# Half of the attention gate's modulation computed as VectorE dot products during the input projection, and the last TensorE modulation tiles moved by eight steps

**Profile.** One profiled execution on the slowest core, in us unless ns is written; L12 is line 12 of the kernel. 1 busy time (PEld: TensorE's weight loads), 2 busy tenths in 40 slices (PEclk: granted clock), 3 DMA queues, 4 the chain that ended last, 5 costly groups with the idle time before them and its releaser, 6 DMA issues.

```text
span 1796.4 us, 22651 instructions
## 1 busy us (share of the span) xinstructions
PE 1763.2 (98%) x9499; PEld 1526.4 (85%) x9499; DVE 947.0 (53%) x1276; ACT 659.8 (37%) x952; POOL 125.9 (7%) x172
## 2 busy tenths in 40 slices
PE   5999999999999999999999999999999999999998
PEld 4667666677778879999999999999999988888886
DVE  5554578633657677356656633333333455555554
ACT  3422354443464344222222222222222344454542
POOL 1001045420300010000000000000000000000000
PEclk9999999999999999999999999999999999999999
DMA  9988777775322242345454443433333333333331
GB/s 395 349 331 318 299 270 273 294 265 228 114 104 94 104 177 117 118 172 203 167 207 188 182 147 117 140 118 124 135 117 140 119 124 134 117 138 121 121 113 71
DMA packets 47046, 317.37 MB, mean 177 GB/s; under 512 B 5433, under 2 KB 7665, under 8 KB 10017
## 3 DMA queue, kind: packets, MB, share of 16 engines
q1 hardware_dynamic: 44592, 305.35, 45.4%
q0 software_dynamic: 2288, 10.56, 1.8%
q10 hardware_dynamic: 64, 0.02, 0.0%
HBM read 310.52 MB, written 5.39 MB: 176 GB/s over the span
## 4 chain that ended last, share of the span: by engine, by line
PE 93%; DVE 3%; DMA 2%; ACT 1%; issue 0%; POOL 0%; SPq 0%; DVEq 0%; POOLq 0%; ACTq 0%
PE ps L1158 41%; PE ps L934 7%; PE ps L936 7%; PE ps L935 7%; PE ps L828 7%; PE ps L829 7%; PE ps L827 7%; PE ps L806 3%; DMA raw<-in_weights 2%; PE ps L1048 1%; PE ps L1071 1%; DVE wlo L1224 1%; PE ps L1106 1%; PE ps L894 1%; PE ps L896 1%; PE ps L895 1%
## 5 line engine op out<-in xcount | busy, mean ns | idle before, releaser
L1224 DVE TENSOR_TENSOR wlo<-raw,whi 128x1024 fp32r<-128x1024 f32 x376 | 459.8, 1236 | 692.6 <-ACT whi L460 692.1
L460 ACT ACTIVATE whi<-raw 128x1024 fp32r<-128x1024 f32 x376 | 392.3, 1058 | 829.7 <-PE ps L1158 507.0
L1158 PE MATMUL ps<-h_hi,whi 128*128 128x384 f32 x1408 | 471.4, 335 | 0.5 <-DVE h_lo L1303 0.5
L1158 PE MATMUL ps<-h_hi,wlo 128*128 128x384 f32 x1408 | 470.4, 334 | 0.0
L1158 PE MATMUL ps<-h_lo,whi 128*128 128x384 f32 x1408 | 470.3, 334 | 0.0
L1158 PEld LDWEIGHTS ps<-h_hi,whi 128*128 128x128 f32 x1408 | 264.3, 188 | 0.7 <-issue 0.7
L1158 PEld LDWEIGHTS ps<-h_lo,whi 128*128 128x128 f32 x1408 | 264.3, 188 | 0.0
L1158 PEld LDWEIGHTS ps<-h_hi,wlo 128*128 128x128 f32 x1408 | 264.3, 188 | 0.0
L934 PE MATMUL ps<-whi,h_hi 128*128 128x512 f32 x624 | 259.8, 416 | 0.2 <-DVE wlo L1224 0.2
L936 PE MATMUL ps<-wlo,h_hi 128*128 128x512 f32 x624 | 244.5, 392 | 0.0
L935 PE MATMUL ps<-whi,h_lo 128*128 128x512 f32 x624 | 243.6, 390 | 0.0
(11 more groups left out here) (257 smaller groups left out, 1363.6 us busy)
## 6 DMA issues: line engine op xcount, KB each, us to landing
raw<-in_weights SPq DMA_DIRECT2D x278, 1024.0 KB, 4.9
raw_x<-in_weights SPq DMA_DIRECT2D x6, 1024.0 KB, 18.5
xT<-in_x_t SPq DMA_DIRECT2D x4, 768.0 KB, 7.0
out<-x_sb SPq DMA_DIRECT2D x6, 512.0 KB, 2.7
x_sb<-in_x_sample POOLq DMA_DIRECT2D x1, 2048.0 KB, 11.0
sbc<-silu_rows POOLq DMA_DIRECT2D x1, 2048.0 KB, 8.2
gw<-in_lru_gate_w SPq DMA_DIRECT2D x4, 256.0 KB, 3.3
out<-U POOLq DMA_DIRECT2D x4, 256.0 KB, 5.6
```

What stands on the lines that cost most here:

```text
L460: nc.scalar.activation(whi[:, 2 * (g % RING) + b], raw_of(t)[:, HK * b:HK * b + HK].rearrange("p k n -> p (k n)"), ACT.Copy).then_inc(w_hi, 1)
L1158: return nc.tensor.matmul(ps[bank][:, 0:T], w[:, k % KH * P:(k % KH + 1) * P], xs[:, k, :], start=first, stop=last)
L1224: V.tensor_tensor(wlo[:, 2 * SLOT[t] + b], raw_of(t)[:, HK * b:HK * b + HK].rearrange("p k n -> p (k n)"), whi[:, 2 * (g % RING) + b].bitc ...
```

**Timings so far.**

| quantity | value |
|---|---|
| time, median of 3 runs | 1798.86 us (1798.84 to 1799.16) |
| the profiled execution's own time | 1798.27 us |
| span of the profile | 1796.4 us |
| TensorE busy (PE) | 1763.2 us, 98% |
| VectorE busy (DVE) | 947.0 us, 53% |
| ScalarE busy (ACT) | 659.8 us, 37% |
| GpSimd busy (POOL) | 125.9 us, 7% |
| TensorE in the chain that ended last | 93% |
| granted TensorE clock, mean | 0.999 |

**Reference program.**

```python
def layer(x, cond, l, mixer):
    mod = (silu(cond) @ w_mod[l] + b_mod[l])[:, None, :]      # w_mod: 2048 x 12288
    sh_m, sc_m, g_m, sh_f, sc_f, g_f = split(mod, 6)          # six vectors of 2048 per condition
    h = rmsnorm(x, norm_g[l, 0]) * (1.0 + sc_m) + sh_m
    m, ctx_out = mixer(h @ w_in[l], l)                        # w_in: 2048 x 5120; four kinds of mixer heads
    x = x + g_m * rmsnorm(m @ w_out[l], norm_g[l, 1])         # g_m is first needed here
    h = rmsnorm(x, norm_g[l, 2]) * (1.0 + sc_f) + sh_f
    a, g = split(h @ w_ffn_in[l], 2)
    x = x + g_f * rmsnorm((silu(g) * a) @ w_ffn_out[l], norm_g[l, 3])
    return x, ctx_out
```

**Modification.** The first eight of the sixteen 128-column blocks of `g_m` leave TensorE: two groups of four modulation tiles drop out of `MOD_K0`. For each of the eight blocks a transposed tile of `w_mod` (128 x 2048) is loaded instead, and VectorE multiplies it with the broadcast condition rows and accumulates, once for each of the two conditions. The work of a block is cut into two parts: four instructions of 512 elements and two of 1024. The sixteen parts stand in slots between the gaps of steps 28 to 34 (two slots in each step, three in steps 31 and 33). Steps 28 to 35 hold no modulation tiles on TensorE; the eight tiles that stood last now stand in steps 36 to 39. The broadcast rows (`sbm`) are four loads from the DRAM copy of the conditions, issued by GpSimd, and the cache load `kvD` moves to another address and to a later place in GpSimd's program. ScalarE waits for the end of the dots before it evicts the output of the ninth column block, which overwrites the rows.

```diff
--- before.py
+++ after.py
@@ -56,10 +56,20 @@
 STEPS = IN_STEPS + OUT_N * KG
 
 FINE = 4
-MOD_K0 = [16, 0, 18, 2] + [4 * j for j in [5, 1, 6, 2, 7, 3] + list(range(8, 20))]
+MOD_K0 = [16, 0, 18, 2] + [4 * j for j in [5, 1, 6, 2, 7, 3] + list(range(10, 20))]
 MOD_W = [2] * FINE + [4] * (len(MOD_K0) - FINE)
 MOD_ENDS = [sum(MOD_W[:m + 1]) for m in range(len(MOD_W))]
 GATE_F = 4
+
+DOTS = 8
+DOT_FIRST = EARLY * KG + 12
+DOT_SLOTS = {x: c for c, x in enumerate(3 * s + j for s in range(DOT_FIRST, DOT_FIRST + 7)
+                                        for j in range(0 if s in (DOT_FIRST + 3, DOT_FIRST + 5) else 1, 3))}
+
+
+def dot_tiles(s):
+
+    return [DOT_SLOTS[x] // 2 for x in range(3 * s, 3 * s + 3) if x in DOT_SLOTS and DOT_SLOTS[x] % 2 == 0]
 
 
 def mod_keys(m):
@@ -87,7 +97,9 @@
         return 0, []
     if s < EARLY:
         return FINE + s - 2, [0, 1, 2, 3]
-    m, first = 4 + s // 2, s % 2 * 2
+    if DOT_FIRST <= s < DOT_FIRST + 8:
+        return 0, []
+    m, first = 4 + (s if s < DOT_FIRST else s - 8) // 2, s % 2 * 2
     return (m, [first, first + 1]) if m < len(MOD_K0) else (0, [])
 
 
@@ -96,7 +108,7 @@
     plan = mod_keys(0) + mod_keys(1) + [step_key(0)] + mod_keys(2) + mod_keys(3) + [step_key(1)]
     for s in range(2, STEPS):
         m, kgs = mod_tiles(s)
-        plan += [("mod", m, kg) for kg in kgs] + [step_key(s)]
+        plan += [("mod", m, kg) for kg in kgs] + [step_key(s)] + [("dot", j, 0) for j in dot_tiles(s)]
     for f in range(FK):
         plan += [("up", f, part) for part in range(2)]
         if GATE_F <= f < GATE_F + KD:
@@ -113,7 +125,7 @@
 for _t, _key in enumerate(PLAN):
     if _key[0] in ("mod", "fine"):
         MOD_NO[_t] = len(MOD_NO)
-    elif _key[0] != "gate":
+    elif _key[0] not in ("gate", "dot"):
         GEMM_NO[_t] = len(GEMM_NO)
 
 EXTRA = 3
@@ -124,6 +136,8 @@
     early = {("fine", m, j) for m in (2, 3) for j in range(2)} | {("mod", m, kg) for m in (4, 5) for kg in range(KG)}
     freed = {t: t for t in range(N_TILES)}
     freed[TILE[step_key(0)]] = TILE["fine", 3, 1] + 0.5
+    for x, c in DOT_SLOTS.items():
+        freed[TILE["dot", c // 2, 0]] = TILE[step_key(x // 3 + 1)] + 0.5
     held, slot, use, prior = {}, [], [], []
     for t, key in enumerate(PLAN):
         open_to = range(RAW + EXTRA) if key in early else range(RAW)
@@ -230,7 +244,7 @@
     pT = at("pT", [P, T], X0 + 7168)
     pb = [at(f"pb{s}", [P, T], X0 + 8704 + s * 1536) for s in range(2)]
     kvA = at("kvA", [P, 2, 512], X0 + 11776)
-    kvD = at("kvD", [P, 2, 256], U0 + 55296)
+    kvD = at("kvD", [P, 2, 256], U0 + 64512)
     nabias = at("nabias", [P, 4, 2, 4, GRID_W], U0 + 12288)
     kvC = at("kvC", [P, 2, 512], U0 + 20480)
     rows_st = at("rows_st", [8, P], X0 + 15872)
@@ -268,6 +282,10 @@
     srow = at("srow", [2 * KD, P], U0 + 58880)
     sbc = at("sbc", [P, 2, D], U0 + 51200)
     product = at("product", [P, D], U0 + 43008)
+    sbm = [[at(f"sbm{c}{b}", [P, D // 2], off) for b, off in enumerate(offs)]
+           for c, offs in enumerate(((U0 + 49152, U0 + 53248), (U0 + 57344, X0 + 16384)))]
+    dot_out = at("dot_out", [P, NC], X0 + 20480)
+    dot_sum = at("dot_sum", [P, DOTS, 2, 3], U0 + 66560)
 
     par = at("par", [P, 3, P], P0)
     pc1, pc2, ident = par[:, 0], par[:, 1], par[:, 2]
@@ -336,6 +354,7 @@
         jh, jl = sem("jh"), sem("jl")
         fin = sem("fin")
         srow_t, srow_ok, srow_w, sbc_in, dot_ok = (sem(n) for n in ("srow_t", "srow_ok", "srow_w", "sbc_in", "dot_ok"))
+        sbm_in, sbm_last, gm_ok = sem("sbm_in"), sem("sbm_last"), sem("gm_ok")
         stored = sem("stored")
         block = ctx.enter_context(nc.Block())
 
@@ -429,6 +448,8 @@
                         sp.wait_ge(w_used, 2 * GEMM_NO[last] + 2)
                     elif PLAN[last][0] == "gate":
                         sp.wait_ge(dot_ok, 2 * PLAN[last][1] + 2)
+                    elif PLAN[last][0] == "dot":
+                        sp.wait_ge(gm_ok, 6 * PLAN[last][1] + 6)
                     else:
                         sp.wait_ge(m_used, MOD_NO[last] + 1)
                 if PLAN[t] in GATES_AT:
@@ -614,6 +635,8 @@
                         n = s // KG
                         if n == EARLY and tb == 0:
                             act.wait_ge(rpb_w, 80)
+                        if n == IN_N - 2 and tb == 0:
+                            act.wait_ge(gm_ok, 6 * DOTS)
                         if n == IN_N - 1 and tb == 0:
                             act.wait_ge(pv_ps, A0)
                         u_out(n, [tb])
@@ -1538,6 +1561,40 @@
                 dve.wait_ge(y_sq, TB * n + tb + 1)
                 V.tensor_tensor(y1[n][:, tb, :], y1[n][:, tb, :], ps[4 + 2 * (n % 2) + (tb > 0)][:, :], ALU.mult).then_inc(y_g, 1)
 
+            def gate_part(x):
+
+                if x not in DOT_SLOTS:
+                    return
+                j, second = DOT_SLOTS[x] // 2, DOT_SLOTS[x] % 2
+                t = TILE[("dot", j, 0)]
+                w = raw_of(t).rearrange("p k n -> p (k n)")
+                lo_, hi_ = slice(0, D // 2), slice(D // 2, D)
+                if second:
+                    if j == 0:
+                        dve.wait_ge(sbm_last, 16)
+                    dve.wait_ge(gm_ok, 6 * j + 4)
+                    for c, dst in ((0, w[:, lo_]), (1, w[:, hi_])):
+                        V.scalar_tensor_tensor(dst, w[:, hi_], 1.0, sbm[c][1][:, :], ALU.mult, ALU.mult,
+                                               accum_out=dot_sum[:, j, c, 2:3]).then_inc(gm_ok, 1)
+                    return
+                if j == 0:
+                    dve.wait_ge(sbm_in, 48)
+                dve.wait_ge(raw_in[SLOT[t]], 16 * USE[t])
+                for b in range(2):
+                    q = slice(NC * b, NC * b + NC)
+                    if b or j:
+                        dve.wait_ge(gm_ok, 6 * j + 2 * b)
+                    for c, dst in ((0, dot_out[:, :]), (1, w[:, q])):
+                        V.scalar_tensor_tensor(dst, w[:, q], 1.0, sbm[c][0][:, q], ALU.mult, ALU.mult,
+                                               accum_out=dot_sum[:, j, c, b:b + 1]).then_inc(gm_ok, 1)
+
+            def gate_columns():
+
+                dve.wait_ge(gm_ok, 6 * DOTS)
+                m = modc[:, G_M:G_M + DOTS, :]
+                link(V.tensor_reduce(m, dot_sum[:, :, :, :], AX_X, ALU.add))
+                link(V.tensor_tensor(m, m, pc1[:, 32 + G_M:32 + G_M + DOTS].unsqueeze(2).to_broadcast([P, DOTS, 2]), ALU.add))
+
             for s in range(STEPS):
                 i, phase = (s - EARLY * KG) // 3, (s - EARLY * KG) % 3
                 lru = 0 <= i < 4
@@ -1559,6 +1616,7 @@
                     lru_conv(i)
                 if s:
                     lo(*step_key(s + 1))
+                gate_part(3 * s)
                 if n > 0:
                     for tb in range(TB):
                         y1_gate(n - 1, tb)
@@ -1578,6 +1636,7 @@
                     gap(s, 0)
                     if KG - 1 in kgs:
                         mod_out(m)
+                gate_part(3 * s + 1)
                 if lru and phase == 1:
                     lru_decay(i)
                 if lru and phase == 2:
@@ -1594,6 +1653,9 @@
                     gain(SC_F, 2, True)
                 if s >= EARLY * KG:
                     gap(s, 1)
+                gate_part(3 * s + 2)
+                if s == IN_STEPS - KG:
+                    gate_columns()
                 if -1 <= n < OUT_N - 1:
                     diagonal(G_M, n + 1, 1, 2 * n + 2)
 
@@ -1733,7 +1795,6 @@
             pool.dma_start(lamw[:, :, :].rearrange("p j d -> p (j d)"),
                            bass.AP(tensor=lam_w.tensor, offset=0, ap=[[0, P], [1, 256]])).then_inc(tab_in, 16)
             pool.wait_ge(rpb_w, 80)
-            pool.dma_start(kvD[:, :, :], cgqa.rearrange("b a j p h d -> p (b a j) (h d)")).then_inc(kvd_in, 16)
 
             def halves(v, left):
 
@@ -1787,6 +1848,9 @@
                 pool.dma_start(dst, src).then_inc(stored, 16)
                 stores[0] += 16
 
+            def silu_half(c, b):
+                return bass.AP(tensor=silu_d.tensor, offset=D * c + D // 2 * b, ap=[[0, P], [1, D // 2]])
+
             for n in range(4):
 
                 pool.wait_ge(l_xp, n + 1)
@@ -1803,6 +1867,12 @@
                     G.tensor_scalar(neglam[:, :], lamt[:, 0:1], 1.0, -LAM_INIT, ALU.mult, ALU.add).then_inc(lam_ok, 1)
                 if n == 1:
                     norm_d(4, DQ, 0, 0, 18)
+                if n == 3:
+                    pool.wait_ge(l_gate, 12)
+                    pool.dma_start(kvD[:, :, :], cgqa.rearrange("b a j p h d -> p (b a j) (h d)")).then_inc(kvd_in, 16)
+                    pool.wait_ge(srow_w, 16)
+                    for c, b in ((0, 0), (1, 0), (0, 1)):
+                        pool.dma_start(sbm[c][b][:, :], silu_half(c, b)).then_inc(sbm_in, 16)
                 if n == 2:
                     rope(DQ, 4, 32, 192, 320)
                     rope(DK, 2, 32, 192, 320)
@@ -1810,6 +1880,7 @@
```

(3 more changed lines are left out.)

**After the run.** Run time went up by 0.77%.

The changed kernel takes 1813.31 us (1811.09 to 1814.48) against 1798.86 us, a ratio of 1.0077 with a 95% interval of 1.0065 to 1.0088. It is slower by 0.8%.

The account below looks back on a forecast made before the run. The prediction took TensorE to bound the kernel in steps 28 to 35. Removed work of -9.1 us plus 3 us of new waits made -6 us: 1792.8 us, between 1789 and 1800.

Parts of the forecast that it names:

- Eight modulation tiles and two turns (transposes of finished groups) are worth 9.1 us on TensorE: TensorE, steps 28 to 35: removing eight modulation tiles and two turns of four transposes takes 9.1 us off the path.
- A block of dots takes 5.6 us: VectorE: 3.0 us for the four-piece part plus 2.6 us for the two-piece part; 45 us in all.
- Most of VectorE's lag is absorbed and 3 us of waits remain on TensorE: VectorE falls some 6 us behind over seven steps; gaps in attention tasks absorb most, leaving 3 us of new TensorE waits.
- The strongest way to the other side: Dot slots push evictions past TensorE's need, 0.8 us in each of 16, 13 us in all: 1803 us; slower had 0.12.
- Nothing from the loads, which become fewer: Weight loads in the changed stretch: they become fewer, so they add no new waits on TensorE.
- The eight moved tiles are worth nothing by themselves: Eight modulation tiles only move from steps 32 to 35 to steps 36 to 39, worth nothing by itself.

**Why the prediction was wrong.**

**The measured outcome and its cause.** The change takes 8.6 us of TensorE work away (1790.65 us without dots and dot tiles, against 1799.25 before) and brings in two costs that are larger together. The dots alone put the time up by 11.8 us, to 1802.44; their tiles alone, with hardly any dot work, by 8.6 us, to 1799.25. Both together make 22.7 us, to 1813.31, a little more than the sum of 20.4. The main cause of the first cost is VectorE and GpSimd holding each other up: with GpSimd's rotary operations left out as well, the dots alone took 1792.40 us. The cause of the second is weight tiles that arrive too late for steps 36 and 37: with the order of the loads changed, and all work kept, the changed kernel took 1806.01 us, 7.3 less. (A step is one weight tile of a projection; steps 28 to 39 stand where the change acts.)

**Eight modulation tiles and two turns (transposes of finished groups) are worth 9.1 us on TensorE: right.** With dots and tiles left out, the kernel gained 8.6 us.

**A block of dots takes 5.6 us: wrong where it mattered.** The estimate came from the existing dots, which run late in the kernel, where the page shows GpSimd idle. Here is VectorE in the changed kernel, first while GpSimd's rotary step runs, then after it (start us, us, instruction):

```profile
355.56 1.21 DVE L1588 SCALAR_TENSOR_TENSOR raw<-raw,sbm 128x512 f32<-128x512 f32 x1
...
358.39 1.76 DVE L1577 SCALAR_TENSOR_TENSOR raw<-raw,sbm 128x1024 f32<-128x1024 f32 x1
...
360.08 3.43 DVE L1247 TENSOR_TENSOR wlo<-raw,whi 128x1024 fp32r<-128x1024 f32 x2
...
368.00 0.55 DVE L1467 TENSOR_REDUCE smalls<-ps 128x1 f32<-128x384 f32 x1
...
385.39 2.36 DVE L1247 TENSOR_TENSOR wlo<-raw,whi 128x1024 fp32r<-128x1024 f32 x2 [2.12 <-ACT whi L481]
387.67 0.69 DVE L1588 SCALAR_TENSOR_TENSOR dot_out<-raw,sbm 128x512 f32<-128x512 f32 x1
...
390.50 0.55 DVE L1467 TENSOR_REDUCE smalls<-ps 128x1 f32<-128x384 f32 x1
...
392.35 1.22 DVE L1577 SCALAR_TENSOR_TENSOR raw<-raw,sbm 128x1024 f32<-128x1024 f32 x1
```

A dot of 512 elements takes 1.21 us beside GpSimd and 0.69 alone, one of 1024 elements 1.76 and 1.22, a pair of low-part splits 3.43 and 2.36. The row maximum, which reads PSUM, takes 0.55 us in both. The first block took 8.0 us (352.10 to 360.08); a later one took 4.9 us (387.67 to 390.24 and 391.22 to 393.50). The kernel before shows the price already: beside the same rotary step its splits, which take 2.36 us a pair elsewhere, took up to 3.40:

```profile
349.26 3.40 DVE L1224 TENSOR_TENSOR wlo<-raw,whi 128x1024 fp32r<-128x1024 f32 x2 [2.55 <-ACT whi L460]
```

GpSimd pays too (its operations of one kind, at the start of the rotary step and in the middle):

```profile
350.36 0.73 POOL L1840 TENSOR_TENSOR pool_t<-U,tables 128x256 f32<-128x256 f32 x1
...
357.34 1.72 POOL L1840 TENSOR_TENSOR pool_t<-U,tables 128x256 f32<-128x256 f32 x1
```

The Trainium skill says in "SBUF — State Buffer", section "Who interferes with whom", that a VectorE instruction with two inputs in SBUF contends with a GpSimd instruction that reads SBUF, and one with at most one SBUF input, outside certain fast modes, does not. The rows above agree: the dots and the splits have two SBUF inputs and slow down, the row maximum has none and does not.

**Most of VectorE's lag is absorbed and 3 us of waits remain on TensorE: mis-sized.** The dots alone lengthened steps 29 to 34 by 11.0 us (75.1 against 64.1). In steps 29 and 30, beside the rotary step, they took 26.5 us where those steps need 20.3, because VectorE was full. With the rotary operations left out as well, the dots alone cost 1.8 us in the whole kernel (1792.40 against 1790.65). So, as long as the tiles are left out, the lag that was foreseen from VectorE's own load is indeed absorbed; what is not absorbed is the time that it loses beside GpSimd. The strongest way to the other side put 13 us on slots of dots that push each eviction past TensorE's need; that is near the 11.8 us measured by luck, since without the rotary operations those slots cost 1.8 us, and it left out the second cost.

With the tiles in place this is less clean. The changed kernel without the rotary operations took 1807.07 us, 16.4 more than with neither dots nor tiles, where 1.8 and 8.6 make 10.4. What the rest is was not taken apart. Its trace shows two places: steps 31 to 33 take 39.9 us (33.1 with neither), where the split of a late tile is followed by dots and these by an eviction that TensorE waits for (2.5 us), and step 37 takes 20.1 us (15.6), where a pair of splits takes 5.95 us beside a GpSimd addition of 4.60 us.

**Nothing from the loads, which become fewer: wrong.** Steps 28 to 35 load eight tiles fewer, but steps 36 to 39 load eight more: SyncE's queue moves 305.35 MB before and after, and what changed is the order. When the tile of a step was issued by SyncE and when it landed, in us, from the load records of three traces (the last column: the projection tile ahead of the modulation tiles in the queue, 1806.01 us):

| | before | changed | projection tile first |
|---|---|---|---|
| tile of step 36: issued, landed | 421.0, 426.6 | 432.6, 439.7 | 415.7, 422.6 |
| step 35 begins | 434.5 | 432.1 | 431.1 |
| tile of step 37: issued, landed | 421.9, 429.0 | 449.6, 456.6 | 432.1, 441.8 |
| step 36 begins | 446.4 | 451.7 | 444.3 |

In the changed kernel a modulation tile of step 36 stands ahead of step 36's projection tile and needs the buffer of step 34, so both wait until step 34 has ended; for step 37 the same holds with step 35. A tile should land about when the step before its own begins, since ScalarE's and VectorE's programs split it there, in front of the attention work of that step. Some 3 us of lateness did no harm before (the tile of step 34 landed at 411.9 us, step 33 began at 408.7, and TensorE was busy all the time from 380 to 435 us); here the two tiles are 7.7 and 4.9 us late. The changed kernel's chain of waits shows what a late tile does (start us, us):

```profile
432.60 7.13 DMA raw<-in_weights
...
439.75 1.06 ACT whi L481
...
440.83 0.98 DVE wlo L1247
...
441.98 1.22 DVE wlo L1247
443.19 0.27 DVE U L1493
...
443.60 1.62 PE ps L1094 x6
445.22 0.64 PE ps L1057 x3
445.86 0.43 PE ps L957
```

ScalarE waits for the load of step 36, VectorE waits for ScalarE, the eviction (L1493) stands behind the split in VectorE's program, and TensorE, in the middle of step 35, waits for that eviction. The waits of TensorE alone hide the cause: they name the eviction (engine, tile, line, releaser: us in total, times, longest).

```profile
PE ps L1094 <- DVE U L1493: 8.6, 3, 4.6
PE ps L1094 <- ACT pT L613: 2.6, 2, 2.1
```

SyncE's own waits, 330 to 500 us, say that it is the queue and not late dots:

```profile
SPq L462 <- PE ps L959: 152.8, 13, 16.1
SPq L462 <- PE ps L829: 8.1, 10, 1.4
SPq L462 <- DVE raw L1588: 0.4, 1, 0.4
```

Only 0.4 us of its waiting ended with a dot. And with each dot cut to 8 elements steps 35 and 36 still took 37.6 us, while the changed order of the loads brought them to 26.3 us with all the dots in place.

**The eight moved tiles are worth nothing by themselves: right for TensorE, wrong for the queue.** With neither dots nor dot tiles the move costs next to nothing (8.6 us gained of 9.1): there the tile of step 36 landed at 399.7 us, 17.6 us before step 35 began, and that of step 37 at 433.6, 3.0 us after step 36 began. Behind eight dot tiles that hold their buffers, the moved tiles block the queue. Which of the two kinds of tile is more to blame was not tried apart.

**After the longer waits TensorE is slow for a while: not foreseen.** In the chain above TensorE had stood idle for 4.61 us before 443.60, and the next projection matmuls come 0.43 us apart instead of 0.23, as at 1.2 GHz in place of 2.4; the granted clock of 440 to 460 us is 0.91, a mean of stretches at both. This goes with the waits, and it is no small part of the loss. From 340 to 500 us TensorE is idle for 16.0 us in the changed kernel and 2.2 before, and the granted clock, 1.00 before, is 0.96 from 340 to 380, 0.94 from 380 to 435 and 0.92 from 435 to 500 us. As an estimate, that is up to 0.04 x 40 + 0.06 x 55 + 0.08 x 65 = 10 us more.

**What to carry to other kernels.**

Before work is put on VectorE, see what GpSimd does in the same stretch, and take the price of an instruction with two SBUF inputs from rows where GpSimd is as busy; the same dots, with their tiles left out, cost 11.8 us beside the rotary step and 1.8 us without it. When tiles are moved in a plan that one queue serves in order, follow the tile that the bounding engine needs next: what stands ahead of it, which buffer that waits for, and when the first engine in line asks for it; a tile that is not even multiplied can hold up one that is. A wait that TensorE shows for an eviction may begin at a load three engines away, so follow the chain back.

**What was not expected of the hardware.**

VectorE and GpSimd made each other's instructions longer by more than half: 0.69 to 1.21 us for a dot of 512 elements, 0.73 to 1.72 us for a GpSimd multiplication of 256 columns. From 352 to 380 us both were busy nearly all the time (27.69 and 26.61 of 28 us), and GpSimd's rotary step, which ended at 369.9 us before the change, ended at 379.7 us.

The two meet again in step 37, where GpSimd makes one long addition. With the dots alone (start us, us, instruction):

```profile
462.75 4.57 POOL L1900 TENSOR_TENSOR nabias<-nabias,tables 128x2048 f32<-128x2048 f32 x1 [6.49 <-DMA nabias<-rpb_pad]
463.20 4.14 DVE L1301 TENSOR_TENSOR modc<-modc,par 128x8 f32<-128x8 f32 x1
```

VectorE's addition of 8 columns takes 0.17 us at the median; here both instructions end at 467.3 us. Whether a short one falls on the long one depends on when it comes: in the changed kernel VectorE's addition took 0.74 us at most.
